# Sub-blocks of the expert stage moved four at a time as 4 KB rows, without GpSimd's copy

### What does this kernel compute?

```python
def moe_ffn(x2, router_w, router_bias, w_exp_gate, w_exp_up, w_exp_down):
    expert_idx, gates = route(x2, router_w, router_bias)      # 2 of 16 experts for each token
    flat_e = expert_idx.reshape(-1)
    order = jnp.argsort(flat_e)
    tok = order // TOP_K
    ...
    buf = jnp.zeros((n_blocks * MOE_BLOCK, d), x2.dtype).at[dest].set(x2[tok])   # rows sorted by expert
    def expert_block(args):
        xb, e = args
        hb = jax.nn.silu(xb @ w_exp_gate[e]) * (xb @ w_exp_up[e])
        return hb @ w_exp_down[e]
    yb = lax.map(expert_block, (buf.reshape(n_blocks, MOE_BLOCK, d), block_expert))
    y_sorted = yb.reshape(n_blocks * MOE_BLOCK, d)[dest]
    return jax.ops.segment_sum(y_sorted * g_sorted[:, None], tok, num_segments=n_tok)
```

### What does the change do?

`xg` becomes one buffer of 128 rows of 4 KB (a quad: four sub-blocks, one row on each partition), fetched by one transfer of whole rows. TensorE transposes it in eight 128x128 tiles during the last sub-block of the quad before; VectorE copies the two PSUM banks to `xq`, and a quarter of `xq` to `xt` for each sub-block. GpSimd's copy is gone. The next fetch may start once the buffer has been transposed. Results are copied by four 32-partition copies into `yb`, now two quads of 128 whole rows, and a quad is stored by one transfer. The first quad is picked from `x` already transposed, but for its first sub-block. VectorE's loop runs over quads.

```diff
-LAND = 16 * QUAD
+LAND = 16
...
-        xg = at(179, "xg", [P, 3 * QUAD, WIDE])
-        yb = at(191, "yb", [P, 2 * QUAD, WIDE])
-        xt = at(199, "xt", [P, 2, LANES, SUB])
+        xg = at(179, "xg", [P, D])
+        xq = at(187, "xq", [P, QUAD, DT, SUB])
+        yb = at(191, "yb", [P, 2, D])
+        xt = at(199, "xt", [P, DT, SUB])
...
                     def fetch_quad():
-                        sp.wait_ge(S["xcp"], taken)
+                        sp.wait_ge(S["xbt"], taken)
                         sp.wait_ge(xg_in, x_goal)
-                        for _ in range(QUAD):
-                            fetch(bass.ds(sp.snap(xrow, min_val=0, max_val=MAX_SUBS + 3), 1), bass.ds(sp.snap(slot, min_val=0, max_val=3 * QUAD - 1), 1))
-                            sp.reg_add(xrow, xrow, 1)
-                            sp.reg_add(slot, slot, 1)
...
+                        sp.dma_start(xg[:, :], quads[bass.ds(sp.snap(xrow, min_val=1, max_val=FILLS - 1), 1)].rearrange("q s d -> (q s) d")).then_inc(xg_in, 16)
+                        sp.reg_add(xrow, xrow, 1)
                         sp.reg_add(x_goal, x_goal, LAND)
-                        sp.reg_add(taken, taken, QUAD)
+                        sp.reg_add(taken, taken, 1)
...
                     def store_quad():
                         sp.wait_ge(S["yevd"], gy)
                         sp.wait_ge(yst, y_goal)
-                        for _ in range(QUAD):
-                            sp.dma_start(lanes(xbuf[bass.ds(sp.snap(yrow, min_val=0, max_val=MAX_SUBS + 3), 1)]), yb[:, bass.ds(sp.snap(yslot, min_val=0, max_val=2 * QUAD - 1), 1), :]).then_inc(yst, 16)
...
+                        sp.dma_start(quads[bass.ds(sp.snap(yrow, min_val=0, max_val=FILLS - 1), 1)].rearrange("q s d -> (q s) d"), yb[:, bass.ds(sp.snap(yslot, min_val=0, max_val=1), 1), :].rearrange("p o d -> p (o d)")).then_inc(yst, 16)
...
-                    def turn_next():
-                        pe.wait_ge(S["xcp"], gc)
-                        turn_x(xs)
-                        pe.reg_add(gc, gc, 1)
+                    def turn_quad():
+
+                        pe.wait_ge(xg_in, gc)
+                        for k in range(DT):
+                            m = nc.tensor.transpose(bank[2 + k // 4][:, k % 4 * P:(k % 4 + 1) * P], xg[:, k * P:(k + 1) * P], ident)
                         m.then_inc(S["xbt"], 1)
+                        pe.reg_add(gc, gc, LAND)
...
-                            else:
-                                turn_next()
+                            with pe.If(pe.snap(lane, min_val=0, max_val=3) > 2):
+                                turn_quad()
...
+                    def take_y(lane):
+
                         dve.wait_ge(S["yd"], gy)
...
+                        for j in range(LANES):
+                            m = nc.vector.tensor_copy(yb[r, bass.ds(dve.snap(yslot, min_val=0, max_val=1), 1), j * WIDE:(j + 1) * WIDE].rearrange("p o n -> p (o n)"), bank[5][j * SUB:(j + 1) * SUB, 0:WIDE])
+                        m.then_inc(S["yevd"], 1)
...
+                    def next_quad():
+
+                        dve.wait_ge(S["xbt"], gx)
+                        for h in range(2):
+                            m = nc.vector.tensor_copy(xq[:, :, 4 * h:4 * h + 4, :].rearrange("p l k r -> p k l r"), bank[2 + h][:, :].rearrange("p (k l r) -> p k l r", l=QUAD, r=SUB))
+                        m.then_inc(S["xqe"], 1)
...
+                        if lane == QUAD - 1:
+                            next_quad()
+                        nc.vector.tensor_copy(xt[:, :, :], xq[:, (lane + 1) % QUAD, :, :]).then_inc(S["xbl"], 1)
+                        if not first:
+                            take_y((lane + 3) % QUAD)
...
-                        nc.gpsimd.tensor_copy(xs[:, :], xg[:, bass.ds(pool.snap(slot, min_val=0, max_val=3 * QUAD - 1), 1), :].rearrange("p o n -> p (o n)")).then_inc(S["xcp"], 1)
```

More of the change, by code:

```diff
@@ L161, in build @@
         choose = at(203, "choose", [P, TT, P])
-        xs = at(206, "xs", [P, WIDE])
+        x0 = at(206, "x0", [P, WIDE])
         pairs4 = at(199, "pairs4", [P, 2, 4 * TT * N_EXP])
@@ L221, in build @@
         dstk = cols(2 * TT)
-        lbias, tick = cols(1), cols(1)
+        lbias = cols(1)
         assert col[0] < 1024
@@ L227, in build @@
         xrows = xbuf.rearrange("b p d -> (b p) d")
-        def lanes(ap):
-            return ap.rearrange("b r (j c) -> (b j) r c", j=LANES)
+        quads = xrows.rearrange("(q s) d -> q s d", s=P)
         cst_in, init, filled, stored = sem("cst_in"), sem("init"), sem("filled"), sem("stored")
@@ L239, in build @@
             sc nm ex pn ptr pte pv mla opd vd stdd lnx lng lnb lnp x1d x1e lg sgd used_d pfx nbd
-            rwd lbm lbd cntd dn_free xrd xgd chosen1 gud yd xcp hbz chain_d mixs_l mixs_m nz lnm lnm_p chosen scd c4d xal
-            xbt sgs hbd xbl htt hth yevd allst
+            rwd lbm lbd cntd dn_free xrd xgd chosen1 gud yd hbz chain_d mixs_l mixs_m nz lnm lnm_p chosen scd c4d xal
+            xbt x0t xqe sgs hbd xbl htt hth yevd allst
             sp_abs sp_exp pad""".split()
@@ L315, in _ @@
                 sp.dma_start(rb[:, :], a["rb"][:, :]).then_inc(init, 16)
-                whole, x_goal, y_goal, taken, gy, slot, xrow, yslot, yrow = (sp.alloc_register(n) for n in ("s_whole", "s_xgoal", "s_ygoal", "s_taken", "s_gy", "s_slot", "s_xrow", "s_yslot", "s_yrow"))
-                base, next_taken = sp.alloc_register("s_base"), sp.alloc_register("s_next")
-                sp.reg_mov(x_goal, 0)
+                whole, x_goal, y_goal, taken, gy, xrow, yslot, yrow = (sp.alloc_register(n) for n in ("s_whole", "s_xgoal", "s_ygoal", "s_taken", "s_gy", "s_xrow", "s_yslot", "s_yrow"))
+                base = sp.alloc_register("s_base")
+                sp.reg_mov(x_goal, LAND)
                 sp.reg_mov(y_goal, 2 * LAND)
-                sp.reg_mov(taken, 2)
+                sp.reg_mov(taken, 1)
                 sp.reg_mov(gy, 1)
@@ L375, in store_quad @@
                         sp.wait_ge(yst, y_goal)
[L376 to L380 removed]
+                        sp.dma_start(quads[bass.ds(sp.snap(yrow, min_val=0, max_val=FILLS - 1), 1)].rearrange("q s d -> (q s) d"), yb[:, bass.ds(sp.snap(yslot, min_val=0, max_val=1), 1), :].rearrange("p o d -> p (o d)")).then_inc(yst, 16)
+                        sp.reg_add(yrow, yrow, 1)
+                        sp.reg_add(yslot, yslot, 1)
+                        sp.reg_mod(yslot, yslot, 2)
                         sp.reg_add(y_goal, y_goal, LAND)
@@ L387, in _ @@
                     sp.wait_ge(scat, 16 * 2 * TT * (ly + 1))
[L388 to L393, removed]
+                    for r, first in ((xrow, 1), (yslot, 0), (yrow, 0)):
                         sp.reg_mov(r, first)
+                    fetch_quad()
                     with sp.Fori(1, sp.snap(whole, min_val=N_EXP // QUAD, max_val=MAX_SUBS // QUAD)):
@@ L416, in _ @@
                 pe.reg_mov(gd, 1)
-                pe.reg_mov(gc, 5)
+                pe.reg_mov(gc, 2 * LAND)
+                lane = pe.alloc_register("pe_lane")
                 pe.wait_ge(cst_in, 16)
@@ L643, in _, with pick_first, pick_turned, turn_first @@
                     m.then_inc(S["cntd"], 1)
-                    def pick_rows(which, b):
+                    def pick_first():
                         for i in range(TT):
                             for j in range(LANES):
-                                m = nc.tensor.matmul(bank[b][j * SUB:(j + 1) * SUB, 0:WIDE], choose[:, i, which * SUB:(which + 1) * SUB], x[:, i, j * WIDE:(j + 1) * WIDE], start=(i == 0), stop=(i == TT - 1))
+                                m = nc.tensor.matmul(bank[3][j * SUB:(j + 1) * SUB, 0:WIDE], choose[:, i, 0:SUB], x[:, i, j * WIDE:(j + 1) * WIDE], start=(i == 0), stop=(i == TT - 1))
                         m.then_inc(S["xrd"], 1)
-                    def turn_x(rows):
-                        for c in range(2):
-                            m = nc.tensor.transpose(bank[2][:, c * P:(c + 1) * P], rows[:, c * P:(c + 1) * P], ident)
+                    def pick_turned():
+                        n = P - SUB
+                        for k in range(DT):
+                            for i in range(TT):
+                                m = nc.tensor.matmul(bank[1 if k < 4 else 6][:, k % 4 * n:(k % 4 + 1) * n], x[:, i, k * P:(k + 1) * P], choose[:, i, SUB:P], start=(i == 0), stop=(i == TT - 1))
+                        m.then_inc(S["xrd"], 1)
+                    def turn_first():
+                        for c in range(2):
+                            m = nc.tensor.transpose(bank[2][:, c * P:(c + 1) * P], x0[:, c * P:(c + 1) * P], ident)
+                        m.then_inc(S["x0t"], 1)
+                    def turn_quad():
+                        pe.wait_ge(xg_in, gc)
+                        for k in range(DT):
+                            m = nc.tensor.transpose(bank[2 + k // 4][:, k % 4 * P:(k % 4 + 1) * P], xg[:, k * P:(k + 1) * P], ident)
                         m.then_inc(S["xbt"], 1)
```

(138 more changed lines are left out.)

8 lines of the change are left out of this document (1 added, 7 removed).

### Where does the old version spend its time?

How to read it: one execution, slowest core, us unless ns; L and a number is a source line. 1 busy time by engine, 2 the same in 40 slices (tenths; PEclk the granted TensorE clock), 3 DMA queues, 4 the chain that set the end, 5 groups by cost and what they waited for, 6 DMA issues and landing times.

```text
span 1364.0 us, 27123 instructions
## 1 busy us (share of the span) xinstructions
PE 1055.9 (77%) x10708; PEld 693.7 (51%) x10708; DVE 521.9 (38%) x1017; ACT 299.7 (22%) x501; POOL 138.3 (10%) x154
## 2 busy tenths in 40 slices
PE   7999889994949494976079998899939869494930
PEld 6877657852515252533068776578515435252520
DVE  5367585731202120213563675857302112120217
ACT  4236663310000000001132366633100000000001
POOL 0200000020000000000522000100200000000007
PEclk9999999997969796978579999999969879796975
DMA  9522115588959696752512221165958859686714
GB/s 367 197 71 71 57 63 235 213 338 302 407 210 383 231 372 238 305 209 84 195 47 93 76 71 55 66 241 216 406 214 321 356 206 373 226 354 233 282 50 174
DMA packets 67438, 293.49 MB, mean 215 GB/s; under 512 B 4256, under 2 KB 26016, under 8 KB 42272
## 3 DMA queue, kind: packets, MB, share of 16 engines
q10 hardware_dynamic: 21376, 165.68, 30.9%
q1 hardware_dynamic: 41376, 109.93, 21.8%
q0 software_dynamic: 4608, 16.78, 3.2%
HBM read 263.01 MB, written 29.36 MB: 214 GB/s over the span
## 4 chain that ended last, share of the span: by engine, by line
PE 39%; DMA 27%; SPq 12%; issue 11%; DVE 8%; ACT 2%; POOL 1%; POOLq 0%; DVEq 0%; ACTq 0%
DMA xg<-xbuf 20%; PE bank L424 7%; PE bank L426 7%; PE bank L425 7%; PE bank L672 6%; SPq L358 6%; PE bank L682 6%; SPq L377 5%; DMA xbuf<-yb 4%; DVE x L1361 2%; DMA xbuf<-x,small 1%; PE bank L534 1%; DMA yg<-xbuf,small 1%; PE bank L655 1%; POOL xbuf L1421 1%
## 5 line engine op out<-in xcount | busy, mean ns | idle before, releaser
L672 PE MATMUL bank<-ring,xt 128*32 128x256 f32 x5120 | 294.6, 382 | 5.8 <-issue 2.4
L672 PEld LDWEIGHTS bank<-ring,xt 128*32 128x32 f32 x5120 | 160.8, 110 | 116.0 <-issue 18.3
L682 PE MATMUL bank<-ring,ht 128*32 128x256 f32 x2560 | 171.5, 413 | 18.4 <-DVE yb L1309 18.3
L938 ACT ACTIVATE sg<-bank 64x256 f32<-64x256 f32 x80 | 30.4, 380 | 655.6 <-PE bank L672 655.6
L655 PE MATMUL bank<-cst,xs 128*128 128x128 f32 x156 | 36.4, 318 | 145.7 <-POOL xs L1432 145.7
L1323 DVE TENSOR_TENSOR hb<-bank,sg 64x256 f32<-64x256 f32 x80 | 33.3, 417 | 294.4 <-ACT sg L938 293.6
L682 PEld LDWEIGHTS bank<-ring,ht 128*32 128x32 f32 x2560 | 80.6, 117 | 82.3 <-issue 27.6
L424 PE MATMUL bank<-xt_hi,hi_a 128*128 128x512 f32 x272 | 108.8, 400 | 3.7 <-DVE xt_lo L986 3.7
L425 PE MATMUL bank<-xt_lo,hi_a 128*128 128x512 f32 x272 | 107.3, 394 | 0.0
L426 PE MATMUL bank<-xt_hi,lo_a 128*128 128x512 f32 x272 | 107.2, 394 | 0.0
L655 PEld LDWEIGHTS bank<-cst,xs 128*128 128x128 f32 x156 | 16.4, 147 | 178.4 <-POOL xs L1432 150.0
(11 more groups left out here) (226 smaller groups left out, 1409.1 us busy)
## 6 DMA issues: line engine op xcount, KB each, us to landing
ring<-we_in ACTq DMA_DIRECT2D x26, 4096.0 KB, 16.4
ring<-we_in ACTq DMA_DIRECT2D x26, 2048.0 KB, 21.5
raw_a<-wm_in SPq DMA_DIRECT2D x50, 512.0 KB, 3.4
ring<-we_in SPq DMA_DIRECT2D x6, 4096.0 KB, 13.8
ring<-we_in SPq DMA_DIRECT2D x6, 2048.0 KB, 13.6
xbuf<-yb SPq DMA_DIRECT2D x88, 128.0 KB
xg<-xbuf SPq DMA_DIRECT2D x80, 128.0 KB
xbuf<-cst SPq DMA_DIRECT2D x14, 512.0 KB, 9.1
```

The lines of the kernel that those rows point to most:

```text
L672: m = nc.tensor.matmul(bank[0][j * SUB:(j + 1) * SUB, 0:WIDE], xt[:, k % 2, k // 2, :], chunk(e, 4 * (1 - j // 2) + k // 2)[:, c0:c0 + WID ...
L682: m = nc.tensor.matmul(bank[5][j * SUB:(j + 1) * SUB, 0:WIDE], ht[:, t % 2, t // 2, :], chunk(e, 8 + t)[:, j * WIDE:(j + 1) * WIDE], start ...
```

### How fast was the old version?

| of the profiled execution | value |
|---|---|
| its own time | 1365.98 us |
| span of the trace | 1364.0 us |
| mean granted TensorE clock, share of full | 0.892 |
| TensorE busy | 1055.9 us (77%) |
| VectorE busy | 521.9 us (38%) |
| GpSimd busy | 138.3 us (10%) |
| bytes moved by DMA | 293.49 MB, mean 215 GB/s |
| share of the chain that ended last: TensorE, DMA, SyncE's queue | 39%, 27%, 12% |
| of it, fetches `xg<-xbuf` | 20% |

### Faster or slower?

Faster: a run takes 14.4% less time than it did.

The change took the kernel from 1369.33 to 1173.25 us (medians of four runs each): ratio 0.8559, 95% interval 0.8532 to 0.8586, or 196 us less.

The account below looks back on a forecast made before the run. It took TensorE's waits for slow row fetches as the bound: 162 us of waits plus 18 us for the down matmuls less 40 us for weight waits is 140 us, so 1370 to 1230 us, range 1192 to 1278.

Parts of the forecast that it names:

- only the messenger: In both expert stages: TensorE's waits on GpSimd's row copy are really waits for the fetch, which ends last.
- one quad of lead: Buffer one quad deep instead of three: a fetch has some 25 us of TensorE's work to land in, enough.
- the 29 us of a fetch: Fetch of a 512 KB quad in the chain: some 29 us because 512 pieces of 1 KB share DMA engines with weights.
- the 10 us forecast: Fetch of a quad after the change, as 128 pieces of 4 KB: expected to land in some 10 us.
- 162 us of waits: TensorE's waits in both expert stages: 83.3 and 62.4 us for rows, 16.2 us for a store; nearly all goes.
- 18 us for the clock: Down matmuls after each wait take 3.57 us instead of 1.91; eleven waits fewer give back some 18 us.
- 40 us for new waits for weights: TensorE would now and then wait for weights, only three being buffered: 20 us a layer given back.
- The floor of 252 us a stage: DMA limit of an expert stage: 101 MB at 401 GB/s takes 252 us, beside 267 us of TensorE's work.
- Put at nothing: TensorE's transposes: the same in number after the change, so no gain was counted for them.
- The other side: Fetch still 29 us: some 15 us of new wait in each of 18 quads, about 1475 us; slower given 0.04.

### Why was the prediction wrong?

**Main cause.** The kernel before moved rows on 4 of the 16 DMA engines, because its transfers had the four column quarters as outermost dimension; the changed kernel's transfers have 128 rows outermost and run on all 16. That all but ended TensorE's waits for rows (145.7 us before, 0.2 us after). Shown from both sides: the kernel before, with only its slicing changed so that 32 rows come outermost (same 1 KB pieces, same four transfers a quad, same buffers and copy), took 1200.0 us against 1362.6 us; the changed kernel, with its 128 rows cut into transfers of 124 and 4 (4 small packets a transfer, stores alone at no more than 103 GB/s), took 1391.2 us. The trace names no engines; the numbers 4 and 16 are read from the small packets that transfers leave (with 32 rows outermost the kernel before leaves 2016 more for the same 168 transfers, 12 each) and from a DMA share of a quarter, at 95 GB/s, where fetches and stores of before ran alone.

**Right: what bound the kernel.** The prediction said that TensorE waited for fetched rows and that GpSimd's copy was only the messenger. With the copy put back into the changed kernel the time was 1173.1 us against 1173.3 us. It also said that one quad of lead is enough: with a buffer of one quad TensorE's waits for fetches are 0.2 us.

**Wrong: the reason for the slow fetch.** The prediction put the 29 us of a fetch down to its 512 pieces of 1 KB, which the change makes 128 pieces of 4 KB. With 1 KB pieces put back in the changed kernel, on 16 engines, it took 1182.3 us in one transfer a quad and 1181.6 us in four: 8 to 14 of the 196 us, by medians or by ratios to the kernel before. What a quad puts on the fullest engine goes with the times, in bytes and not in pieces (estimates, the 512 KB shared evenly by the engines): 128 KB on each of four engines in the kernel before (128 pieces) and in the changed kernel on four engines (32 pieces), at 1362.6 and 1391.2 us; 32 KB on each of 16 in the changed kernel (8 pieces) and with 1 KB pieces put back (32 pieces), at 1173.3 and some 1182 us. So it was luck that the change ended the waits: it was made for larger pieces, and whole rows brought 128 rows outermost with them. A fetch did land in the 10 us forecast (8.6 us), but with 1 KB pieces in one transfer on 16 engines it took 16.9 us, and TensorE waited only 3.6 us for it. A sign was in the trace before: 272 packets of fetches and stores in 23 us, beside 1194 of weights, with all 16 engines 97% busy with weights.

**Wrong: the terms of the sum.** It was 162 us of waits plus 18 us for the clock less 40 us for new waits for weights, 140 us; measured were 196 us.
- 40 us were given back for waits for weights. They came to 9.1 us. The floor of 252 us a stage came from 401 GB/s, said to be the best stretch of the kernel before; it wasn't, as that trace has 416 GB/s from 958 to 985 us and 423 GB/s from 345 to 368 us. The changed kernel holds 420 GB/s, which makes the floor 240 us for 101 MB. That is under TensorE's 252 and 250 us, so TensorE's own work all but sets the length of a stage (271 and 257 us). With its other short waits, TensorE's idle time in the stages went from 168 to 26 us: 142 us gained where the sum had 162 - 40 = 122.
- 18 us were counted for the clock in the down matmuls, and that held: they took 171.5 us and take 154.7 us, 16.8 us less, at a mean granted clock of 0.87 and 0.88 of full before and 0.99 and 1.00 now. Put at nothing were the transposes of fetched rows, as being the same in number. 156 of them took 36.4 us in pairs (0.44 us a pair, 0.69 us after a wait), and 160 take 21.8 us in groups of eight (1.09 us a group): 14.6 us less. With smaller differences both ways, TensorE's busy time in the stages fell by 29.5 us (266.8 and 265.2 to 252.3 and 250.2 us).
- Left out: the last stores of each layer, on the path to the gather of results. From the last matmul to the gather it was 17.7 and 17.5 us, and is 7.9 us: 19.4 us.

**The other side didn't come.** It was about 1475 us, with the fetch at 29 us still and 15 us of new wait in each quad. A fetch lands in 8.6 us. On four engines the changed kernel did end slower than before, at 1391.2 us, mostly by another way than that: 144.4 us of waiting for weights and 19.8 us for rows.

### What carries over to other kernels?

Estimate for each transfer how many DMA engines it uses before counting its pieces: look at the outermost dimension of its slices, and in the profile at the small packets (16 a transfer here with 32 or 128 rows outermost, 4 with 4 quarters, and 4 for 124 and 4 rows), or at stretches in which the DMA engines are busy to a quarter (95 GB/s here) and yet something waits. Here 32 rows instead of 4 quarters outermost were worth 163 us, and in the changed kernel one transfer of 128 rows instead of four of 32 was worth 38 us (1211.0 to 1173.3 us), though both leave 16 small packets a transfer. Transfers on few engines can also slow the wide ones beside them: with 4 KB pieces on four engines a 4 MB load of weights landed after 33.2 us instead of 20.2 us (medians).

### What did the runs show that was not expected?

- The kernels whose transfers touch 32 partitions at a time moved less, though with 16 small packets a transfer: with a quad cut into four transfers of 32 whole rows the DMA engines moved 383 GB/s and the kernel took 1211.0 us; with four transfers of 128 quarter rows it was 406 GB/s and 1181.6 us, with as many transfers and small packets (6272). The kernel before with its slicing changed also moves 32 partitions at a time, at 384 GB/s, and took 1200.0 us. What limits it was not isolated.
- Which of two waits shows depends on the size of the pieces: on four engines, 1 KB pieces left the weights at 16.4 us a 4 MB load (median) and TensorE with 145.7 us of waits for rows, and 4 KB pieces cut those to 19.8 us and left the weights at 33.2 us. If the engines took packets of the two queues in turn, both would follow: on four engines, 272 packets in 23 us are 68 on each, beside 75 of weights. It was not tested by itself.
- In the kernel before the issue of a fetch itself could block SyncE's queue, for up to 22.6 us (0.66 us in the median); in the changed kernel no issue of a fetch or store took over 0.37 us.
